# Eight fp32 matmul passes with an unread result, in TensorE's two waits of the norm between feed-forward and linear attention

## The diff under test

`unread` gets its two operands as parameters, with the earlier ones as defaults. Behind the last feed-forward block TensorE waits for the first four additions to `h` of that block, issues five fp32 passes of 512 columns with the weights `ident` (128 x 128) and the moving operand `reset` (128 x 512) into bank 0 of PSUM, then the sums, three more such passes, and the spread. Nothing reads bank 0 before the projection overwrites it.

```diff
-            def unread(n):
+            def unread(n, w=M[:, 0, :], x=M[:, :, :].rearrange("p q c -> p (q c)")):
 
                 for _ in range(n):
-                    nc.tensor.matmul(ps[:, 0, :], M[:, 0, :], M[:, :, :].rearrange("p q c -> p (q c)"), start=True, stop=True)
+                    nc.tensor.matmul(ps[:, 0, :], w[:, :], x[:, :], start=True, stop=True)
...
             ff(FFB // 2 - 1)
+            pe.wait_ge(h_added, H_BASE[BOTH] + 4)
+            unread(5, ident, reset)
             norm_sums(BOTH)
+            unread(3, ident, reset)
             norm_spread(BOTH)
             gla_gate_logits()
```

## What the kernel has to compute

```python
# end of the first block
hid = jax.nn.relu(rmsnorm(h, norm_mlp[l]) @ w_ff1[l])
h = h + (hid * hid) @ w_ff2[l]
return rmsnorm(h, norm_final)
...
# start of the second block
hn = rms_norm(h, norm_mixer[i])
h = h + gla_mixer(hn, gla_w_in[j], gla_w_a2[j], gla_b_a[j], gla_o_norm[j], gla_w_out[j])
...
# in gla_mixer
proj = h @ w_in
q, k, v, g, a_lr = jnp.split(proj, ...)
log_a = jax.nn.log_sigmoid((a_lr @ w_a2) + b_a) / GLA_GATE_NORMALIZER
```

## Where the time went without the edit

| what | value |
|---|---|
| time, median of 3 (lowest, highest) | 1436.92 us (1434.98, 1438.52) |
| the profiled execution: its own time, span of its profile | 1437.92 us, 1436.1 us |
| TensorE matmuls busy | 1389.8 us, 97% of the span |
| VectorE, ScalarE, GpSimd busy | 67%, 51%, 5% |
| share of the chain that ended last: TensorE, VectorE, ScalarE | 77%, 6%, 2% |
| granted clock of TensorE, 746 to 747 us | 1.00 |
| the same, every microsecond from 748 to 764 us | 0.50 |
| the same, 764 to 765 us, 765 to 766 us | 0.82, 1.00 |
| the same, every microsecond from 778 to 784 us | 0.50 |
| last feed-forward matmul starts, first projection matmul starts | 744.41 us, 760.50 us |

### One profiled run, no edit

How to read it: one execution, slowest core, us unless ns; L and a number is a source line. 1 busy time by engine, 2 the same in 40 slices (tenths; PEclk the granted TensorE clock), 3 DMA queues, 4 the chain that set the end, 5 groups by cost and what they waited for, 6 DMA issues and landing times.

```text
span 1436.1 us, 18379 instructions
## 1 busy us (share of the span) xinstructions
PE 1389.8 (97%) x6968; PEld 1167.9 (81%) x6968; DVE 963.3 (67%) x1343; ACT 736.1 (51%) x1038; POOL 70.7 (5%) x81
## 2 busy tenths in 40 slices
PE   7999999999999999999989999999999999999997
PEld 4888887788888888888877998878878888887876
DVE  7989884424554545444458867544879999998574
ACT  6767776232332223222245444334558888888452
POOL 2000000000200000000020000002100000000211
PEclk9999999999999999999997999999999999999998
DMA  6011102222322232222221211322221121211311
GB/s 229 34 59 60 59 8 110 88 89 90 116 88 89 90 116 88 100 88 105 88 89 59 89 58 58 103 88 88 88 88 60 58 88 58 81 65 39 123 59 59
DMA packets 19241, 118.22 MB, mean 82 GB/s; under 512 B 2400, under 2 KB 3680, under 8 KB 5616
## 3 DMA queue, kind: packets, MB, share of 16 engines
q1 hardware_dynamic: 18896, 116.38, 22.8%
q0 software_dynamic: 288, 1.05, 0.2%
HBM read 115.32 MB, written 2.10 MB: 82 GB/s over the span
## 4 chain that ended last, share of the span: by engine, by line
PE 77%; DVE 6%; ACT 2%; issue 1%; DVEq 0%; ACTq 0%
PE ps L520 23%; PE ps L522 23%; PE ps L521 23%; PE ps L1011 1%; PE ps L1044 1%; PE ps L1001 1%; PE ps L1042 1%; PE ps L1003 1%; ACT whi L1186 1%; PE ps L616 1%; DVE wlo L1825 0%; PE ps L606 0%; DVE acc L397 0%; DVE st L2307 0%; DVE stlo L2310 0%
## 5 line engine op out<-in xcount | busy, mean ns | idle before, releaser
L520 PE MATMUL ps<-uhi,whi 128*128 128x512 f32 x1100 | 438.9, 399 | 6.7 <-DVE ulo L2344 3.7
L522 PE MATMUL ps<-uhi,wlo 128*128 128x512 f32 x1100 | 431.7, 392 | 0.0
L521 PE MATMUL ps<-ulo,whi 128*128 128x512 f32 x1100 | 431.3, 392 | 0.0
L1825 DVE TENSOR_TENSOR wlo<-wraw,whi 128x2048 fp32r<-128x2048 f32 x104 | 241.0, 2320 | 99.6 <-ACT whi L1186 98.2
L1186 ACT ACTIVATE whi<-wraw 128x2048 fp32r<-128x2048 f32 x105 | 200.3, 1908 | 164.0 <-PE ps L522 162.1
L520 PEld LDWEIGHTS ps<-uhi,whi 128*128 128x128 f32 x1100 | 208.6, 190 | 54.3 <-issue 5.5
L522 PEld LDWEIGHTS ps<-uhi,wlo 128*128 128x128 f32 x1100 | 208.3, 189 | 45.1
L521 PEld LDWEIGHTS ps<-ulo,whi 128*128 128x128 f32 x1100 | 208.8, 190 | 40.9
L520 PE MATMUL ps<-hdhi,whi 128*128 128x512 f32 x256 | 99.6, 389 | 0.0
L521 PE MATMUL ps<-hdlo,whi 128*128 128x512 f32 x256 | 99.6, 389 | 0.0
L522 PE MATMUL ps<-hdhi,wlo 128*128 128x512 f32 x256 | 99.6, 389 | 0.0
(11 more groups left out here) (442 smaller groups left out, 2468.2 us busy)
## 6 DMA issues: line engine op xcount, KB each, us to landing
wraw<-wstream SPq DMA_DIRECT2D x105, 1024.0 KB, 4.8
h<-xT SPq DMA_DIRECT2D x4, 512.0 KB, 5.3
outT<-h SPq DMA_DIRECT2D x8, 256.0 KB, 2.9
s5b<-s5p_d SPq DMA_DIRECT2D x1, 1024.0 KB, 11.7
pe_in<-pT POOLq DMA_DIRECT2D x2, 512.0 KB, 3.8
cst_in<-cst_d SPq DMA_DIRECT2D x5, 64.0 KB, 10.2
reset<-cst_d SPq DMA_DIRECT2D x1, 256.0 KB, 11.2
ones<-cst_d SPq DMA_DIRECT2D x1, 64.0 KB, 2.0
```

What stands on the lines that cost most here:

```text
L520: nc.tensor.matmul(out, lh, rh, start=start, stop=False, skip_group_check=True)
L521: nc.tensor.matmul(out, lh, rl_, start=False, stop=False, skip_group_check=True)
L522: mm = nc.tensor.matmul(out, ll, rh, start=False, stop=stop, skip_group_check=True)
L1825: V.tensor_tensor(wlo[:, slot, :], wraw[:, slot, :], whi[:, slot, :], ALU.subtract).then_inc(lo_done, 1)
```

## Measured

About level: a run takes 0.2% less time than it did.

| | kernel before | with the change |
|---|---|---|
| time, median (lowest to highest), 10 executions each | 1436.51 us (1434.53 to 1438.52) | 1433.64 us (1432.46 to 1433.97) |
| ratio, 95% interval | | 0.998 (0.9972 to 0.9988) |
| the profiled execution: its own time, span | 1437.92 us, 1436.1 us | 1433.77 us, 1432.0 us |

The kernel is 2.87 us faster, 0.2%. The interval leaves out 1, so the gain is clear of the noise, small as it is.

What follows compares the result with a forecast made beforehand. TensorE was taken as the limit over the whole run, idle time at the norm costing wait and clock. Savings of 1.75 us in the sums and roughly 2.3 us in the projection made 4.1 us: 1432.9 us, range 1430.0 to 1436.2.

Steps and rivals of the forecast that it cites:

- the granted clock: At the norm, TensorE's clock goes from 1.00 to 0.50 during the first wait, returning at about 764.4 us.
- The five fit into the first wait: Ahead of the sums: five passes take about 4.4 us, from about 744.7 to near 749.1, before sums can start at 749.70.
- The faster sums save 1.75 us: At the norm's sums: 3.6 us now, eight records 1.03 us at full clock; about 1.75 us goes, all on the path.
- The three passes fit "barely" into the second wait: Between sums and spread: three passes take about 2.7 us at full clock, within the 2.85 us of VectorE's root chain.
- its other side: Clock falls during the one-column sums: three passes take some 5 us, spread 2.3 us late, kernel ends at about 1438.9 us.
- The projection catches up 2.3 us: Projection behind the spread: at full clock it keeps pace with VectorE's 1.39 us per chunk, gaining roughly 2.3 us.
- first ten matmuls: Start of the projection: these run at 0.43 us instead of 0.23 us in the kernel before, so it runs behind.
- The sum: 4.1 us: From the norm through the projection: 1.75 us plus roughly 2.3 us saved, with no TensorE wait behind to swallow it.
- The second fall of the clock: Behind the norm, at 778.0 us: it stays, its place moving by a microsecond or so either way.
- Four chances in ten: Between three passes and projection, 4.6 us with only the spread: clock may fall, leaving 1 to 2 us of gain.

## Afterwards

### Why the prediction was right, and where its steps missed

The forecast was 1432.9 us with a range of 1430.0 to 1436.2 us, and "within 0.3%" as the likeliest outcome; measured were 1433.64 us against 1436.51 us. **The main cause is what it named, the granted clock, but the five passes ahead of the sums carry it.** They held it at 1.00 until the one-column sums had run or were in their last microsecond, so that VectorE's roots began 1.4 us earlier, and the clock was back at 1.00 before the projection began, which then took 12.6 us up to its gate matmuls and not 14.3. With the five alone the kernel took 1433.25 and 1433.52 us in two comparisons (ratio 0.9982 both times, as the whole change in the second of them); with the three passes alone, behind the sums, it took 1435.30 us against 1436.36 us; with all eight passes at the same places but on 16 rows instead of 128, the clock fell while they ran and the kernel took 1437.49 us.

Luck had a part in the small error. The forecast assumed that the clock stays up from the first pass to the projection; it fell, and the steps lay so that little of it reached the end.

- **The five fit into the first wait: right.** They took 4.45 us (4.4 forecast, from a call of the program's start), TensorE still waited 0.63 us for the running sums, and the sums began where they had begun, 5.3 us behind the last feed-forward matmul.
- **The faster sums save 1.75 us: too large, 1.4 us measured.** VectorE's root chain starts 2.21 us after the sums, 3.61 us before. Eight records of sums took 1.05 us (1.03 forecast), but the second group had to wait until GpSimd had added up its squares (752.02 us). It started 1.12 us behind the first group, and what follows it started 0.92 us behind it; so about 0.2 of the missing 0.35 us is this wait, which the forecast left out.
- **The three passes fit "barely" into the second wait (2.85 us) at full clock: wrong.** The clock fell at 753.3 us, about when they began, and they took 4.52 us instead of 2.7. That is nearly the case which the prediction told as its other side: the clock falls during the sums, the three passes delay the spread by 2.3 us, and the kernel ends at 1438.9 us. The spread was 1.4 us late, but VectorE was at a weight split until 758.15 us, so only 0.29 us reached the scaling. The 1438.9 us charged the whole delay and neither the sums that are faster by then nor this split, which the prediction itself names.
- **The projection catches up 2.3 us: too large, 1.7 to 1.85 us measured.** From its first matmul to the first gate matmul it took 12.59 us against 14.27 and 14.44 us in two profiles of the kernel before. With the change its 54 matmuls ran 0.23 us apart from start to end, and the kernel before lost only what its first nine or ten lost at 0.43 us. The prediction's own "first ten matmuls" give 2.0 us; what the other 0.3 us should be, it doesn't say.
- **The sum: 4.1 us forecast, 2.9 us measured.** From the profiles it is 1.4 - 0.3 + 1.7 to 1.85 = 2.8 to 2.95 us; the gate matmuls start 27.62 us behind the last feed-forward matmul against 30.36 and 30.51 us.
- **The second fall of the clock moves "by a microsecond or so either way": about right.** It lasted 3.4 us in both profiles with the change, and 6.8 and 3.4 us in two of the unchanged kernel, which alone moved the matmuls behind it by 1.5 us.
- **Four chances in ten that the clock falls between the three passes and the projection:** it didn't in two profiles; it had fallen ahead of that and come back in the passes. Nor was it lost without the three passes. With the five alone the clock fell at the end of the sums (752.5 and 753.3 us in two profiles) and was back at 759.3 and 760.1 us, 1.0 and 0.3 us ahead of the projection. The kernel before had the same spread at the same half clock (3.79 us), yet its clock came back only at 764.4 us, four microseconds into the projection. Whether its earlier fall (747.3 us) matters for that, or only where the clock's steps happened to lie, two profiles of each kernel don't settle.

What the three passes are worth stays near zero: a mean of 1433.73 us over 21 executions with all eight passes, and 1433.82 us over 22 with five. Each mean is over two comparisons. There is a hint that they trade the fastest executions for fewer slow ones (2 against 8 under 1433.0 us, 1 against 5 over 1434.9 us); the counts are small.

### What to carry to other kernels

Where TensorE waits for another engine, price the wait twice: the wait itself, and what the granted clock does to the short matmuls behind it that others wait for (here one-column sums, 3.6 us against 2.2 us). Passes whose result is not read paid here where they filled a wait that another engine's work bounds, and ended before it did; the group that ended after its wait gave nothing measurable. Try each group alone. Give them all 128 rows: with 16 rows they lost the clock here. Before two profiles are compared, count from a landmark just ahead of the change, not from the start.

### What else the runs showed

- TensorE was busy and the clock fell all the same. Passes of 512 columns on 16 rows kept it busy from 745.45 us and the clock still fell to 0.50 at 749.0 us; passes on 128 rows at that place held it at 1.00 until the one-column sums had run.
- With five passes alone the clock came back in one profile while the half-speed spread still ran (759.3 us, in a spread from 755.95 to 759.6 us) and in the other 0.3 us behind it (760.1 us). The same sixteen records at half clock ended at 759.94 us in the kernel before, and the clock stayed at 0.50 for 4.4 us more.
- The same six records at the start of the program took 4.21 us in the first profile of the kernel before and 5.46 us in that of the change, and everything behind them came 1.2 us later. From the last feed-forward matmul ahead of the change on, the two profiles differ by 5.3 us: 2.7 us up to the gate matmuls, 1.6 us by a shorter second fall, 1.0 us behind it. So the 4.1 us between their spans is a mixture, and says little of what the change is worth.
